# Later modulation weights multiplied and added by VectorE alone, modulated tokens made by wide instructions

## What was changed

The 32 rest chunks are multiplied and added by VectorE in one instruction each, four in each tile from the third on, as soon as a chunk has landed; the last of each tile stands between the sum and the reciprocal of the keys' norm. ScalarE and GpSimd have no part in them any more. The tokens of a tile are scaled by their norm in two wide instructions in place, ScalarE scales and shifts each of the eight blocks in place and then rounds four of them at once, and the low part is made by two wide instructions. A tile's signals come in halves instead of quarters; the buffer hT_full is gone.

```diff
...
             elif stage == "rest":
-                if i < 4:
-                    sp.wait_ge(sem("ada_scaled"), ADA0 + i + 1)
-                else:
-                    sp.wait_ge(sem("ada_added"), i - 3)
+                sp.wait_ge(sem("ada_added"), i + 1)
             else:
...
                     if n == 0:
-                        pe.wait_ge(sem("ada_added"), ADA_REST - 4)
+                        pe.wait_ge(sem("ada_added"), ADA_REST)
                     elif n == 1:
...
                                 kv_low_ready(pe, k)
-                            if k % 2 == 0 and part == 2:
-                                pe.wait_ge(sem("hT_low"), QUARTERS * t + k // 2 + 1)
+                            if k % (KT // 2) == 0 and part == 2:
+                                pe.wait_ge(sem("hT_low"), 2 * t + k // (KT // 2) + 1)
                             for half in range(2):
...
-                def scale_ada(c, column, dst=None):
-                    act.activation(slot(c) if dst is None else dst, slot(c), ACT.Copy, scale=cond[:, column:column + 1]).then_inc(sem("ada_scaled"), 1)
+                def scale_ada(c, column):
+                    act.activation(slot(c), slot(c), ACT.Copy, scale=cond[:, column:column + 1]).then_inc(sem("ada_scaled"), 1)
...
                     scale_ada(FIRST["ada0"] + i, KT + i // 2)
-                def scale_rest(i):
-                    landed(act, FIRST["rest"] + i)
-                    if i == 0:
-                        act.wait_ge(sem("ada_turned"), 8)
-                    scale_ada(FIRST["rest"] + i, i // 4, acc[:, i, :] if i < 4 else None)
...
                 def hT_high(t, part):
-                    ks = quarter(part)
-                    act.wait_ge(sem("hT_full"), KT * t + ks.stop)
+                    ks = half_of(part)
                     v = 1 if t >= KT else 0
+                    act.wait_ge(sem("hT_scaled"), 2 * t + part + 1)
+                    columns = token_columns(t)
                     for k in range(ks.start, ks.stop):
-                        last = act.activation(hT_hi[:, t % 2, k, :], hT_full[:, k, :], ACT.Identity, bias=ada[:, v, k:k + 1])
-                    last.then_inc(sem("hT_high"), 1)
+                        last = act.activation(columns[:, k, :], columns[:, k, :], ACT.Identity, scale=gain[:, v, k:k + 1], bias=ada[:, v, k:k + 1])
+                    last.then_inc(sem("hT_shifted"), 1)
+                    act.wait_ge(sem("hT_shifted"), 2 * t + part + 1)
+                    act.activation(hT_hi[:, t % 2, ks, :], columns[:, ks, :], ACT.Copy).then_inc(sem("hT_high"), 1)
...
                 hT_high(0, 0)
-                kv_high(1)
+                for k in range(1, 4):
+                    kv_high(k)
                 hT_high(0, 1)
-                for k in range(2, 6):
+                for k in range(4, KT):
                     kv_high(k)
-                hT_high(0, 2)
-                kv_high(6)
-                hT_high(0, 3)
-                kv_high(7)
                 def keys_out(t):
...
                         act.activation(lam[:, :], lam[:, :], ACT.Exp).then_inc(sem("lam_exped"), 1)
-                    if t >= 2:
-                        for i in range(5 * (t - 2), min(ADA_REST, 5 * (t - 2) + 2)):
-                            scale_rest(i)
                     keys_out(t)
                     root(k_stat[:, :], k_stat[:, :], DH, "k_rooted", (sem("k_summed"), t + 1))
-                    if t >= 2:
-                        for i in range(5 * (t - 2) + 2, min(ADA_REST, 5 * (t - 1))):
-                            scale_rest(i)
                     if t:
...
             def _(pool):
-                def add_product(part, c, done, count, last):
-                    pool.wait_ge(sem("ada_scaled"), count)
-                    if last:
-                        pool.wait_ge(sem(done), last)
-                    pool.tensor_tensor(acc[:, part, :], acc[:, part, :], slot(c), ALU.add).then_inc(sem(done), 1)
                 pool.wait_ge(sem("acc_zero"), 1)
                 for i in range(ADA0):
-                    add_product(2 + i % 2, FIRST["ada0"] + i, "ada_context", i + 1, max(0, i - 1))
+                    pool.wait_ge(sem("ada_scaled"), i + 1)
+                    if i >= 2:
+                        pool.wait_ge(sem("ada_context"), i - 1)
+                    pool.tensor_tensor(acc[:, 2 + i % 2, :], acc[:, 2 + i % 2, :], slot(FIRST["ada0"] + i), ALU.add).then_inc(sem("ada_context"), 1)
                 for k in KV_POOL:
...
-                def hT_full_part(t, part):
-                    v = 1 if t >= KT else 0
+                def hT_scaled(t, part):
+                    ks = half_of(part)
                     if part == 0:
...
                             dve.wait_ge(sem("ctx_spread"), 1)
-                    for k in range(quarter(part).start, quarter(part).stop):
-                        dve.scalar_tensor_tensor(out=hT_full[:, k, :], in0=token_columns(t)[:, k, :], scalar=gain[:, v, k:k + 1], in1=token_rstd(t),
-                                                 op0=ALU.mult, op1=ALU.mult).then_inc(sem("hT_full"), 1)
+                    columns = token_columns(t)[:, ks, :]
+                    dve.tensor_tensor(columns, columns, token_rstd(t).unsqueeze(1).broadcast_to([P, KT // 2, P]), ALU.mult).then_inc(sem("hT_scaled"), 1)
...
-                    v = 1 if t >= KT else 0
-                    dve.wait_ge(sem("hT_high"), QUARTERS * t + part + 1)
-                    for k in range(quarter(part).start, quarter(part).stop):
-                        last = dve.scalar_tensor_tensor(out=hT_lo[:, t % 2, k, :], in0=hT_full[:, k, :], scalar=ada[:, v, k:k + 1],
-                                                        in1=hT_hi[:, t % 2, k, :].bitcast(F32), op0=ALU.add, op1=ALU.subtract)
-                    last.then_inc(sem("hT_low"), 1)
+                    ks = half_of(part)
+                    dve.wait_ge(sem("hT_high"), 2 * t + part + 1)
+                    dve.tensor_tensor(hT_lo[:, t % 2, ks, :], token_columns(t)[:, ks, :], hT_hi[:, t % 2, ks, :].bitcast(F32), ALU.subtract).then_inc(sem("hT_low"), 1)
+                def ada_rest_chunk(i):
+                    c = FIRST["rest"] + i
+                    landed(dve, c)
+                    if i == 0:
+                        dve.wait_ge(sem("ada_turned"), 8)
+                    if i < 4:
+                        dve.tensor_scalar(acc[:, i, :], slot(c), cond[:, 0:1], None, ALU.mult).then_inc(sem("ada_added"), 1)
+                    else:
+                        dve.wait_ge(sem("ada_added"), i - 3)
+                        dve.scalar_tensor_tensor(out=acc[:, i % 4, :], in0=slot(c), scalar=cond[:, i // 4:i // 4 + 1], in1=acc[:, i % 4, :],
+                                                 op0=ALU.mult, op1=ALU.add).then_inc(sem("ada_added"), 1)
...
-                def keys(t):
+                def keys(t, meanwhile):
...
                     dve.tensor_reduce(k_stat[:, :], sq_k.rearrange("p (g d) -> p g d", d=DH), AX_X, ALU.add).then_inc(sem("k_summed"), 1)
+                    meanwhile()
                     dve.wait_ge(sem("k_rooted"), t + 1)
...
-                hT_full_part(0, 0)
+                for part in range(2):
+                    hT_scaled(0, part)
                 kv_low(0)
                 hT_low(0, 0)
-                hT_full_part(0, 1)
-                kv_low(1)
+                for k in range(1, 4):
+                    kv_low(k)
                 hT_low(0, 1)
-                kv_low(2)
-                kv_low(3)
-                hT_full_part(0, 2)
-                hT_low(0, 2)
-                hT_full_part(0, 3)
                 kv_low(5)
-                hT_low(0, 3)
                 kv_low(7)
                 for t in range(KEYT):
+                    rests = iter(range(4 * (t - 2), 4 * (t - 1)) if t >= 2 else ())
                     if t + 1 < KEYT:
-                        for part in range(QUARTERS):
-                            hT_full_part(t + 1, part)
-                            if part == 1 and t in (1, 2):
-                                ada_sums(2 * t + 2, 1)
-                            if part:
-                                hT_low(t + 1, part - 1)
-                        hT_low(t + 1, QUARTERS - 1)
+                        for part in range(2):
+                            hT_scaled(t + 1, part)
+                        if t in (1, 2):
+                            ada_sums(2 * t + 2, 1)
+                        if t >= 3:
+                            for _ in range(2):
+                                ada_rest_chunk(next(rests))
+                        for part in range(2):
+                            hT_low(t + 1, part)
                     if t == 3:
...
                                .then_inc(sem("U_ready"), 1)
-                    keys(t)
+                    last_rests = list(rests)
+                    for i in last_rests[:-1]:
+                        ada_rest_chunk(i)
```

(13 more changed lines are left out.)

## What the kernel has to compute

```python
def ada_params(cvec, w, b):
    m = jax.nn.silu(cvec) @ w + b
    return jnp.split(m, 3, axis=-1)

def modulate(x, g, shift, scale):
    return rms_norm(x, g) * (1.0 + scale) + shift

def split_kv(kv, k_g):
    b, n, _ = kv.shape
    k = rms_norm(kv[..., :QK_WIDTH].reshape(b, n, H_DIFF, 2, DH), k_g)
    v = kv[..., QK_WIDTH:].reshape(b, n, H_DIFF, DV)
    return k, v
...
            hc = modulate(x_ctx, norm_g[i], shift_c, scale_c)
...
                kc, vc = split_kv(hc @ w_in[:, K0:G0], k_g)
            proj = h @ w_in
            q, k, v = split_qkv(proj, q_g, k_g)
            q = apply_axial_rope(q, tabs)
            k = apply_axial_rope(k, tabs)
```

## Where the time went without the edit

| | before |
|---|---|
| median of 3 runs, us | 610.92 (610.79 to 611.9) |
| span of the profiled execution, us | 583.5 |
| TensorE busy | 506.2 us, 87% |
| VectorE busy | 398.3 us, 68% |
| ScalarE busy | 229.1 us, 39% |
| GpSimd busy | 165.2 us, 28% |
| of that, additions of L978, 44 of them | 117.3 us |

### One profiled run, no edit

One profiled execution on the slowest core, in us unless ns is written; L12 is line 12 of the kernel. 1 busy time (PEld: TensorE's weight loads), 2 busy tenths in 40 slices (PEclk: granted clock), 3 DMA queues, 4 the chain that ended last, 5 costly groups with the idle time before them and its releaser, 6 DMA issues.

```text
span 583.5 us, 7804 instructions; the slowest of 8 cores (578.5 to 583.5 us)
## 1 busy us (share of the span) xinstructions
PE 506.2 (87%) x3080; PEld 455.5 (78%) x3080; DVE 398.3 (68%) x615; ACT 229.1 (39%) x400; POOL 165.2 (28%) x95
## 2 busy tenths in 40 slices
PE   5867269999759776999969979999999599999997
PEld 5867257888547665887969858999999599999875
DVE  4899899679998889646885978435111844443986
ACT  5543464377336644510523711220021214332873
POOL 0686951014567556300000450200000410000152
PEclk9988567888677688999999989999999699999999
DMA  8992899353364446236024701799988379999992
GB/s 250 333 322 73 260 300 343 124 146 107 109 213 133 126 142 180 73 120 201 12 72 145 215 2 29 214 256 254 267 269 251 84 201 328 303 302 291 318 320 105
DMA packets 39380, 113.68 MB, mean 195 GB/s; under 512 B 3632, under 2 KB 6960, under 8 KB 39344
## 3 DMA queue, kind: packets, MB, share of 16 engines
q1 hardware_dynamic: 39344, 113.19, 63.4%
HBM read 112.65 MB, written 0.52 MB: 194 GB/s over the span
## 4 chain that ended last, share of the span: by engine, by line
PE 47%; DVE 35%; ACT 6%; issue 5%; DMA 3%; POOL 2%; SPq 1%; POOLq 0%; DVEq 0%; ACTq 0%
PE ps L578 16%; PE ps L698 11%; PE ps L492 7%; DVE acc L1085 5%; DVE k_tmp L1177 4%; DVE acc L1288 4%; PE ps L720 3%; DMA xs<-in_x 2%; PE ps L529 2%; DVE hT_lo L1148 2%; DVE acc L1306 2%; DVE k_tmp L1180 2%; POOL out_lo L1040 2%; DVE hT_full L1140 2%; PE ps L505 1%
## 5 line engine op out<-in xcount | busy, mean ns | idle before, releaser
L978 POOL TENSOR_TENSOR acc<-acc,ring 128x1024 f32<-128x1024 f32 x44 | 117.3, 2696 | 106.8 <-ACT ring L757 106.8
L492 PE MATMUL ps<-kv_hi,hT_hi 128*128 128x512 f32 x160 | 60.1, 462 | 7.0 <-issue 5.1
L698 PE MATMUL ps<-cg,ring 128*128 128x130 f32 x576 | 64.5, 275 | 0.0
L698 PEld LDWEIGHTS ps<-cg,ring 128*128 128x128 f32 x576 | 64.4, 191 | 0.0
L492 PE MATMUL ps<-kv_hi,hT_lo 128*128 128x512 f32 x160 | 57.6, 446 | 1.5 <-DVE hT_lo L1148 1.5
L492 PE MATMUL ps<-kv_lo,hT_hi 128*128 128x512 f32 x160 | 58.1, 449 | 0.9 <-DVE kv_lo L1128 0.9
L757 ACT ACTIVATE ring<-ring,cond 128x1024 f32<-128x1024 f32 x44 | 48.6, 1140 | 21.0 <-DVE acc L1085 20.9
L412 PE MATMUL ps<-dft,xs 128*128 128x148 f32 x256 | 40.8, 329 | 17.0 <-DVE xs L1067 17.0
L412 PEld LDWEIGHTS ps<-dft,xs 128*128 128x128 f32 x256 | 39.6, 224 | 18.0 <-DVE xs L1067 17.9
L800 ACT ACTIVATE hT_hi<-hT_full,ada 128x128 fp32r<-128x128 f32 x80 | 26.8, 392 | 67.0 <-DVE hT_full L1140 66.8
L578 PE MATMUL ps<-pool,ring 128*128 128x148 f32 x384 | 48.5, 289 | 0.0
(11 more groups left out here) (206 smaller groups left out, 861.3 us busy)
## 6 DMA issues: line engine op xcount, KB each, us to landing
ring<-in_ada_w SPq DMA_DIRECT2D x48, 512.0 KB, 5.4
ring<-in_ffn_w_in SPq DMA_DIRECT2D x40, 512.0 KB, 7.0
ring<-in_odd_w_in SPq DMA_DIRECT2D x32, 512.0 KB, 6.0
ring<-in_even_w_in SPq DMA_DIRECT2D x24, 512.0 KB, 4.5
ring<-in_ffn_w_out SPq DMA_DIRECT2D x22, 512.0 KB, 6.8
xs<-in_token_columns SPq DMA_DIRECT2D x10, 512.0 KB, 11.6
xs<-in_x SPq DMA_DIRECT2D x8, 512.0 KB, 11.7
ring<-in_even_w_out SPq DMA_DIRECT2D x8, 512.0 KB, 4.5
```

What stands on the lines that cost most here:

```text
L492: last = pe.matmul(ps[:, KV_BANK(t) + half, :], tok[:, t % 2, k, :], w[:, k, half * BANK:(half + 1) * BANK], start=(k == 0 and part == 0), ...
L698: last = pe.matmul(piece(FFN_BANK(g), j, TAIL), block(c, (k % per_chunk) * 2 * n + j), src[:, k, T0:T0 + TAIL], start=(k == 0 and j % PER_ ...
L978: pool.tensor_tensor(acc[:, part, :], acc[:, part, :], slot(c), ALU.add).then_inc(sem(done), 1)
```

## On the chip

Run time went down by 5.3%.

The changed kernel takes 578.16 us (577.55 to 578.95, 4 runs) against 610.86 us (609.78 to 611.9, 4 runs): a ratio of 0.947, 95% interval 0.9452 to 0.9489, 32.7 us less. The forecast was 586 us with 578 to 595 as the range, so the time lies at the lower end of the range.

What follows compares the result with a forecast made beforehand. TensorE was taken to bound the changed keys and values stage at 13.7 us a tile: seven tiles in 96 us, 28 less, with 3 to 4 given back. So 610.9 - 25 = 586 us, range 578 to 595.

Steps and rivals of the forecast that it cites:

- The third tile ends at 119.8 us, so seven tiles take 124.4 us.: Keys and values stage before the change: from the third tile's end to 244.2 us, seven tiles at 17.8 us each.
- The late tiles wait for VectorE's rotation of the keys, whose L1177 and L1180 are stretched by GpSimd.: Late tiles of the stage: the rotation ends last, stretched by GpSimd's additions; it falls from some 9.5 us to 2.1.
- The multiply-add takes 1.3 us without GpSimd.: VectorE's wide multiply-adds in the stage: four a tile at 1.3 us, or 5.2 a tile.
- The way to end slower: In the stage, multiply-adds take about 3.4 us without GpSimd too; VectorE fills some 21 us a tile, kernel about 620 us.
- Four wide instructions of 0.7 us for the tokens.: VectorE's modulated tokens in the stage: 2.8 us a tile instead of 5.5 in 16 pieces.
- VectorE works some 12 us a tile, and TensorE sets the stage at 13.7.: In the changed stage VectorE stays under TensorE's 13.7 us a tile, so seven tiles take 96 us, 28 less.
- The 0.263 us for a matmul: TensorE in the stage: 18 matmuls in 4.73 us, so 12.6 us for a tile's 48.
- Three to four us are given back inside the stage.: Stage losses of 3 to 4 us: ScalarE's first half tile, wide work before the third tile's keys, U scaling in two tiles.
- What follows waits on weights that are already there.: After the stage: the weights are already there, so the gain lasts and the kernel takes 610.9 - 25 = 586 us.

## Looking back

### Why the prediction was right in its main cause, and where a step failed

The main cause of the gain: GpSimd's wide additions had stretched VectorE's instructions with two SBUF inputs, and they are gone. With them alone left out, and no edit to VectorE's work, the last matmul of the keys and values stage started at 196.2 to 208.8 us over the cores instead of 238.5 to 243.8, and the kernel took 588.3 us against 610.5. With useless additions put on GpSimd in the changed kernel it started at 233.7 to 236.9 us instead of 205.5 to 208.6, and the kernel took 610.0 us, as long as the kernel before beside it (610.5).

Step by step:

- *The third tile ends at 119.8 us, so seven tiles take 124.4 us.* Misread. The 18 matmuls that end there are followed by six more of the tile, and it ends at 121.9 us. Seven tiles took 122.3 us, 17.5 each.
- *The late tiles wait for VectorE's rotation of the keys, whose L1177 and L1180 are stretched by GpSimd.* Right. The late tiles of before follow each other every 18.5 us on cores with a granted clock of 0.79 and of 0.89 alike (187 to 225 us), so TensorE does not set them. In the stage the rotation fell from 48.1 us (7.5 + 26.3 + 14.3) to 12.9 (4.2 + 4.5 + 4.2), and the scaling of U, another step of VectorE in two of the tiles whose stretching I had not counted, from 13.4 to 4.8. The Trainium skill, SBUF — State Buffer, section Who interferes with whom, says that a VectorE instruction with two SBUF inputs contends with a GpSimd instruction that reads SBUF, and that one with at most one SBUF input does not, outside certain modes. The traces agree: with the useless additions put in, the first product of the keys, with one input in PSUM, took 0.69 us during an addition, and the next one, with both in SBUF, 1.65.
- *The multiply-add takes 1.3 us without GpSimd.* Right: 1.27, 5.1 a tile. The way to end slower, at 3.4 us each, did not come about.
- *Four wide instructions of 0.7 us for the tokens.* Right: 0.68 and 0.69, 16.0 us of VectorE in the stage instead of 29.5. The small pieces had cost 4.9 us a tile and not 5.5.
- *VectorE works some 12 us a tile, and TensorE sets the stage at 13.7.* The first half is right, 11.8 us. The second failed, in size and in kind. The 0.263 us for a matmul came from a stretch with a granted clock of 0.81, where 48 take 12.6 us; in the changed kernel 48 took 11.62 and 11.67 us, and the turning of the keys 0.52 and not 1.1. On a core with a clock of 1.00 and the additions left out, tiles followed each other every 11.35 us, 48 matmuls in 10.91 (start us, us, what):

```profile
175.14 10.91 PE ps L489 x48
...
186.50 10.92 PE ps L489 x48
```

  The changed kernel takes 12.8 a tile: VectorE has 11.8 us of work in one and waits 6.3 us in all, 0.9 a tile, for ScalarE's high parts. So its late tiles go at the pace of VectorE and ScalarE: when both kernels were timed and profiled again, at a clock of 0.98 to 1.00 over most of the stage, its last matmul started at 205.4 to 206.8 us over the cores, hardly earlier than the 205.5 to 208.6 at 0.88 to 0.97. The two errors, a TensorE that was taken too slow and a wait between VectorE and ScalarE that was left out, partly cancelled: 89.9 us for the seven tiles instead of 96, 32.4 less than before instead of 28.
- *Three to four us are given back inside the stage.* Missed. The third tile ends at 119.1 us, 2.8 earlier than before, but that is TensorE's clock: in those 5 us it was 1.00, and 0.81 before. In the repeated profiles, on the cores of either kernel with a clock near 1.00 there, it ends at some 116 to 119 us in both. The extra work of the tiles with the U scaling is in the 89.9.
- *What follows waits on weights that are already there.* Missed. The last four chunks are added in the last tile, so their slots come free later, and 5.7 us of the chain are the landing of the first projection's weights. From the stage's end to the first scores it is 32.4 us (209.0 to 241.4) against 30.8 (244.2 to 275.0) on the slowest core, 1.6 lost. On the other cores, and in the repeated profiles, up to 5 us are lost (33 to 36 us against 30.9). With the additions left out, the slots free early and the clock near 1.00, none was lost.

The sum by the traces is 32.4 + 2.8 - 1.6 = 33.6 us, beside the measured 32.7. That closeness is not a proof, and that the total came out inside the range is in part luck. The forecast took a saving read from an execution that spans 583.5 us off a time of 610.9, and an execution of that length was never profiled. The two profiled executions behind the sum spanned 583.5 and 575.8 us, only 7.7 apart, as the changed kernel's had the lower clock after the stage. In the second comparison of the two unchanged kernels, where before took 585.1 us, the gain was 24.5 by the medians and 30.6 between the two profiled executions (585.67 and 555.04). The stage ended some 32 to 34 us earlier in both comparisons, by the median of the cores. The changed kernel's other executions there took 559 to 564 us; their slowest cores had a mean clock of 0.90 to 0.91 and their fastest 0.95 to 0.97, and why is open.

The parts don't add up, and the runs show why. With the chunks alone moved to VectorE the last matmul of the stage started at 212.1 to 214.3 us, with the whole change at 205.5 to 208.6. So the wide tokens are worth 6 us at most once GpSimd is silent. Part of these 6 can be TensorE's clock: it was 0.81 in the first four of the seven tiles of the run with the chunks alone, which took 13.1 to 13.6 us, where the 48 matmuls and the turning of the keys take 13.1 at that clock. In the last three, at a higher clock, VectorE was busy for 12.6 to 13.2 us of a tile's 13.1 to 13.8. The wide tokens alone made the kernel 7.5 us slower (618.05 against 610.5), as the next tile's tokens were then the last link of the chain, and a half tile of high parts takes 3.1 us to reach TensorE where a quarter took 1.4.

### What to carry to other kernels

When an instruction takes several times what its like takes elsewhere in the same trace, see what GpSimd runs at that time, and count the inputs in SBUF. Work handed to GpSimd to relieve VectorE can cost VectorE more than it saves: here 28 additions stretched its rotation and its U scaling by 44 us in the stage, while making all the products and sums itself costs it some 39 (28 of 1.27 and 4 of 0.75). Wide instructions save work and lengthen the way to the first result; use them where the engine's work sets the pace, small pieces where the next engine waits. Look also at what comes right after: work that frees a buffer late can hold up the next load. And before a matmul's time is carried into a forecast, read the granted clock of the stretch that it comes from.

### What the runs showed of the hardware

The stretching goes both ways: GpSimd's addition of 128x1024 took 1.89 us where VectorE did not hold it up, 2.6 where low parts of the tokens stood against it, and 2.55 in the mean of the stage before the change.

It also hits a VectorE instruction with one SBUF tensor input: the scaling of U (TENSOR_SCALAR, 296 elements) took 0.91 us in the mean in the kernel before and 0.37 with the additions left out. A reduction of 512 elements (0.68 us) and the product that reads PSUM (0.69) were the same in both.

The granted clock is no fixed property of a kernel. In the run without additions cores 0 to 3 spanned 586 us at a mean clock of 0.83 and cores 4 and 5 spanned 559 at 0.90, with the same program and the stage's ends 12 us apart. Between 120 and 209 us the clock was 0.87 on core 3 and 1.00 on core 4. 0.81 is neither 1.2 nor 2.4 GHz. The Trainium skill, TensorE: Matmul & The Clock Gate, section Seeing it yourself, describes a peak-current limiter that takes a die with three or more cores in dense matmuls to 13/16 of 2.4 GHz. The value fits the 0.81 in these rows.
